# Seven attention loads of a two-layer encoder wait for the first expert dot product

## What was changed

SyncE waits for the first dot of layer 0 before it issues the seven loads. Up to now it issued them as soon as both halves of the layer's input had been added up. Nothing else is moved.

```diff
             sp.wait_ge(x_added, HALVES)
+            sp.wait_ge(dot_done, 1)
             for to, name in ((copies, "copies"), (aq_bias, "aq_bias"), (out_bias_q, "out_bias_q"), (kv_bias, "kv_bias"),
                              (gain_q, "gain_q")):
                 sp.dma_start(to[:], a[name]).then_inc(att_rows_in, DONE)
             for to, name in ((att_bias, "rel_bias"), (mask, "mask")):
                 sp.dma_start(to[:], a[name]).then_inc(att_bias_in, DONE)
```

## The computation

```python
for layer in range(DEPTH):
    h = rmsnorm(x, norm_mix_g[layer])
    x = x + (gmlp_mixer(h, ...) if layer % 2 == 0 else swa_mixer(h, rel_bias, ...))
    h = rmsnorm(x, norm_ffn_g[layer])
    x = x + peer_ffn(h, ...)
return rmsnorm(x, norm_out_g)

# peer_ffn: 8 heads x 16 experts per token
u_sel = jnp.take(u_table, expert, axis=0)      # expert: (T, 128)
v_sel = jnp.take(v_table, expert, axis=0)
act = jax.nn.gelu(jnp.einsum('td,tkd->tk', x, u_sel), approximate=False) * gate
out = jnp.einsum('tk,tkd->td', act, v_sel)
```

## The kernel as it stood

| what | value |
|---|---|
| time before, median of 3 runs | 705.42 us |
| the profiled execution's own time | 704.96 us |
| its span (slowest of 8 cores) | 702.8 us |
| busy: PE, DVE, POOL, ACT | 588.0, 533.6, 321.9, 206.4 us |
| DMA over the span | 279.28 MB, mean 397 GB/s |
| queue of GpSimd's indirect DMAs | 261.37 MB, 90.6% of 16 engines' span |
| queue of the direct loads | 17.45 MB, 7.6% |
| chain that ended last: PE, DMA, DVE, issue | 31%, 28%, 25%, 9% |
| the seven loads | 128 + 4 x 256 + 512 + 64 = 1728 KB, issued at 155.5 to 158.2 us |

### Profiler output for the unedited kernel

One profiled execution on the slowest core, in us unless ns is written; L12 is line 12 of the kernel. 1 busy time (PEld: TensorE's weight loads), 2 busy tenths in 40 slices (PEclk: granted clock), 3 DMA queues, 4 the chain that ended last, 5 costly groups with the idle time before them and its releaser, 6 DMA issues.

```text
span 702.8 us, 7229 instructions; the slowest of 8 cores (656.3 to 702.8 us)
## 1 busy us (share of the span) xinstructions
PE 588.0 (84%) x2132; PEld 284.2 (40%) x2132; DVE 533.6 (76%) x1271; ACT 206.4 (29%) x450; POOL 321.9 (46%) x275
## 2 busy tenths in 40 slices
PE   8999999994999989778786787999986775667776
PEld 4677777773465534223222232333652220011111
DVE  5586799977978778696877969868337879687665
ACT  5586788542031313002020200200432030202002
POOL 6523443255444445455463645456225465444340
PEclk9999999997999999999999999999998898755669
DMA  8999999799999999999999999999997999999995
GB/s 256 319 394 397 422 419 345 301 406 380 420 420 417 421 420 419 420 420 419 420 420 420 421 419 416 419 420 412 422 419 310 421 418 421 418 421 420 419 420 206
DMA packets 44326, 279.28 MB, mean 397 GB/s; under 512 B 6080, under 2 KB 6592, under 8 KB 12928
## 3 DMA queue, kind: packets, MB, share of 16 engines
q0 software_dynamic: 36944, 261.37, 90.6%
q1 hardware_dynamic: 7344, 17.45, 7.6%
HBM read 279.59 MB, written 0.26 MB: 398 GB/s over the span
## 4 chain that ended last, share of the span: by engine, by line
PE 31%; DMA 28%; DVE 25%; issue 9%; ACT 2%; POOL 2%; SPq 1%; POOLq 0%; DVEq 0%; ACTq 0%
DMA uv<-experts,expert 24%; PE ps L1782 10%; DVE gain L1196 7%; DVE w_lo L919 4%; PE ps L1532 3%; PE ps L1496 2%; PE ps L1789 2%; DMA uv<-experts,expert_uv 2%; DVE diag L1231 2%; DMA raw<-stream 2%; PE ps L1498 2%; PE ps L1497 2%; PE ps L1604 2%; PE ps L1647 2%; POOL uv L614 1%
## 5 line engine op out<-in xcount | busy, mean ns | idle before, releaser
L614 POOL DMA_INDIRECT uv<-experts,expert x187 | 227.2, 1215 | 242.0 <-PE ps L1782 129.0
L1782 PE MATMUL ps<-uv,diag 128*128 128x512 f32 (+1 forms) x516 | 246.2, 610 | 50.7 <-DVE diag L1231 49.1
L1196 DVE CUSTOM_DVE_ANT_0 gain<-uv,h_sb 128x1024 f32<-128x1024 f32 x176 | 215.1, 1222 | 51.6 <-DMA uv<-experts,expert 51.2
L1782 PEld LDWEIGHTS ps<-uv,diag 128*128 128x128 f32 (+1 forms) x516 | 88.3, 184 | 187.0 <-DVE diag L1231 110.6
L719 ACT ACTIVATE act_v<-dot 128x1 f32<-128x1 f32 x193 | 39.1, 202 | 364.6 <-DVE dot L1196 360.9
L1789 PE MATMUL ps<-uv,diag 128*64 128x512 f32 x256 | 95.1, 837 | 47.5 <-DVE diag L1231 44.3
L585 POOL DMA_INDIRECT raw<-pairs,pair_row x55 | 68.4, 1244 | 96.9 <-DVE w_lo L919 25.9
L919 DVE TENSOR_TENSOR w_lo<-raw,w_hi 128x1024 fp32r<-128x1024 f32 x72 | 85.2, 1219 | 22.5 <-ACT w_hi L667 22.0
L667 ACT ACTIVATE w_hi<-raw 128x1024 fp32r<-128x1024 f32 x72 | 74.8, 1057 | 27.3 <-PE ps L1498 15.4
L1789 PEld LDWEIGHTS ps<-uv,diag 128*64 128x64 f32 x256 | 15.6, 166 | 120.8 <-DVE diag L1231 113.3
L1231 DVE TENSOR_SCALAR diag<-ident,act_v,gate 128x128 f32<-128x128 f32 x112 | 39.5, 353 | 22.4 <-ACT act_v L719 22.3
(11 more groups left out here) (283 smaller groups left out, 629.4 us busy)
## 6 DMA issues: line engine op xcount, KB each, us to landing
raw<-stream SPq DMA_DIRECT2D x10, 512.0 KB, 10.8
gb<-ln_gb SPq DMA_DIRECT2D x8, 384.0 KB
uv<-experts,expert POOLq DMA_INDIRECT x187
keys<-keys SPq DMA_DIRECT2D x2, 1024.0 KB, 9.4
bias_bc<-bias_rows SPq DMA_DIRECT2D x4, 256.0 KB, 16.6
raw<-pairs,pair_row POOLq DMA_INDIRECT x55, 16.3
ws_rows<-ws_rows SPq DMA_DIRECT2D x1, 768.0 KB
x_sb<-x_win SPq DMA_DIRECT2D x1, 512.0 KB, 4.6
```

Of the source, the lines that this page charges most:

```text
L614: pool.indirect_dma_start(uv[:, uv_at(n), :], None, a[f"experts{layer}"], bass.IndirectOffsetOnAxis(expert[:, col:col + 1], 0), bounds_che ...
L1196: nc.vector.tensor_tensor_reduce(gain[:], uv[:, r, 0:D], rows_of, 1.0, 0.0, ALU.mult, ALU.add, dot[:, s:s + 1]).then_inc(dot_done, 1)
L1782: mm = nc.tensor.matmul(ps[to, ACC + half, :], diag[:, at_diag, cols], uv[:, r, D + half * HALF:D + (half + 1) * HALF], start=s == 0, stop ...
```

## On the chip

New time over old: 1.0030, so close to no change.

The changed kernel takes 707.63 us (median of 20 runs, 706.44 to 708.95), the kernel before 705.55 us (20 runs beside them). The ratio is 1.0030, 95% interval 1.0022 to 1.0037: slower by 2.1 us. One run of the kernel before lay far above its others (722.36 us) and is left out of the ratio.

What follows compares the result with a forecast made beforehand. The prediction took the DMA engines to bound the kernel where the change acts. An idle gap of 2 us less 0.8 us of hidden thin traffic gave +1.2, less slack about +0.8: 706.2 us, range 703.9 to 708.9.

Steps and rivals of the forecast that it cites:

- DMA bounds the kernel there, no byte is removed, so the end moves by what the engines idle or waste: From 175 us to the attention, DMA at 419 to 420 GB/s; 1.77 MB (4.2 us) only moves behind the first dot.
- The gap may run dry for 0 to 4 us, 2 by estimate: Ahead of the first gather at 162.9 us, the queue may run dry and the engines idle: estimate 2 us slower.
- The 1.5 us lost to thin traffic may be hidden among large packets; half of it, 0.8 us, is won: Loss while GpSimd awaits the first indices, at 319 and 263 GB/s; moved loads may hide it, half counted as gain.
- The first gather lands up to 4.2 us sooner, and the loads take that back: Without the loads in its way the first gather gains up to 4.2 us; the loads later take 4.2 us: cancels.
- The byte account: Layer 0's end moves only by what DMA engines idle or waste at the loads' old place against the new one.
- A late mask would hold VectorE, but slots are queued ahead, so nothing: Mask read at 195.4 us, some 25 us after its new issue; nine slots (22 us of transfers) queued ahead, counted as nothing.
- the +0.8 us of the sum: Net slowdown of the whole kernel: +1.2 us from gap and thin traffic, less some slack at the joints.
- +2.0 and -0.8: Idle engines ahead of the first gather, 2 us slower, and thin-traffic loss hidden among large packets, 0.8 us won.
- the 0.4 us of slack that the sum took off: Some slack at the joints, taken off the sum of +1.2 us to leave about +0.8.

## Afterwards

### Why the prediction's range held and its sum was too small

The main cause of the measured 2.1 us (705.55 to 707.63 us) is DMA time lost in layer 0, and it is won back when a gap in the traffic, which the seven loads had filled, is filled again with 512 KB. DMA binds layer 0: 419 to 420 GB/s from 216 to 480 us on every even core, before and after. Lost time is the length of a window times the share by which its rate stays below 420 GB/s. By that measure the change loses 2.08 us more than before (3.25 against 1.16, mean of the four even cores), and layer 0 is 2.1 us longer. Between the last weight pairs, issued at 151.9 us, and the first gather, issued at about 163, there is only a backlog, since GpSimd waits 10.0 us for the first indices. With all seven loads late the backlog ended early, and the rate on the slowest core fell to 152 GB/s at a DMA share of 0.63 from 164 to 166 us. Around this gap the change loses 0.8 us more than before, and behind it, where the loads now run beside gathers, 1.3 us more.

Two runs show the gap's part. With the relative bias alone (512 KB) back in the gap and the other six still late, the kernel took 705.51 us against 705.08 us for the kernel before, where all seven late took 707.16 us against 704.96 us (both with the mask added later, so that nobody waits for it); the 3.37 us of lost time fell by 1.50 us around the gap and by 0.49 us behind it. With all seven loads waiting for the 24th dot, far from the gap, the loss around the gap stayed at 1.87 us, and the kernel took 706.10 us against 705.08 us.

Point by point:

- *DMA bounds the kernel there, no byte is removed, so the end moves by what the engines idle or waste.* Right. With the loads issued at both places, 1.77 MB more in all, layer 0 grew by 4.5 us, 4.2 of them the bytes at 420 GB/s.
- *The gap may run dry for 0 to 4 us, 2 by estimate.* Right in kind, too large: up to 9 us behind the first gather the change loses 1.86 us and the kernel before 1.03, so +0.8 us. The gap was thin before as well. The 1.5 us that the prediction counted as lost there is core 2's, the highest of the four even cores (0.45 to 1.60 us).
- *The 1.5 us lost to thin traffic may be hidden among large packets; half of it, 0.8 us, is won.* This step failed, in sign. The late loads lost time again: +1.26 us between 9 and 53 us behind the first gather. They do so without an empty gap just ahead of them too: 0.51 us with all seven delayed to the 24th dot, where the gathers are steady, 0.50 us with a second copy that went out 17 to 20 us behind the first gather's issue, and 0.72 us with six of them (1216 KB) behind the first dot and the relative bias in the gap. What thinner traffic in the gap wins, 0.5 us around the gap in that last run, is lost again behind it. How much of the 1.26 us the empty gap adds, and how much goes with the place right behind the first dot, no run separates.
- *The first gather lands up to 4.2 us sooner, and the loads take that back.* It landed 5.7 and 6.3 us after its issue on two even cores of the changed kernel, and 9.0 and 9.6 us on two of the kernel before: about 3.3 us sooner. Its dot gained only 1.0 us in the mean of the even cores (1.3 on the slowest), as VectorE was still at the indices. The byte account doesn't hang on it.
- *A late mask would hold VectorE, but slots are queued ahead, so nothing.* Right that it costs nothing, but the wait did come: the mask was issued at 176.0 us on the slowest core, so it had 19 us and not 25 until VectorE wanted it, and it landed after 26.0. The profile would have led elsewhere: the mask's transfer is 4% of the chain that ended last, with a wait of 6.95 us. With the mask alone late, VectorE waited 5.3 to 5.7 us and the kernel took 705.19 us against 704.96 us. From 192 to 204 us, around that wait, its DMA moved 408 to 423 GB/s.
- The forecast was 706.2 us and within 0.2% the likeliest, with 0.37 for slower by more; 707.63 us lies in the range of 703.9 to 708.9. The time came out slower by 0.3%, nearly three times the +0.8 us of the sum. The terms as they were: +0.8 and +1.3 instead of +2.0 and -0.8; the 0.4 us of slack that the sum took off shows in no run. That the sum is off by only 1.3 us is in part luck, for the gap was taken too large and the late loads too small, and the two errors offset each other.

What the late loads lose beside the gathers has a cause that stays open. Their rows are thinner (0.5 to 4 KB beside 8 KB), and the odd cores issue the same loads at the same time: from 174 to 180 us they moved 252 to 277 GB/s in the changed kernel and nothing before. No run moved one without the other. Where the two came apart, with the loads issued twice, the even cores lost 0.25 us (0.04 before) while the odd cores' second copy ran, and 0.36 us (0.05 before) while their own did, so both may have a part.

Open too is the clock: in three of four even cores of the changed kernel's profiled execution the granted clock fell between 510 and 520 us (0.66 in the window below, core 0), and the stretch from the second keys load to layer 1's first gather took 21.7 to 22.0 us instead of 20.5.

```profile
507.00:512.00 5.00, 4.36 (x29) 3.46 (x27) 3.48 (x15) 3.00 (x17) 1.59 (x2) 1.00 1.01 421
512.00:517.00 5.00, 4.33 (x30) 3.21 (x31) 1.92 (x9) 3.00 (x5) 0.48 (x1) 0.66 1.02 419
517.00:522.00 5.00, 5.00 (x47) 3.06 (x44) 0.42 (x1) 0.04 (x1) 0.53 (x1) 1.00 1.02 417
```

It isn't needed for the cause. With all seven late and the mask added in slot 24, no even core of the profiled execution showed it, the mean granted clock of the even cores over the runs that the ratio compares was 0.935, no lower than that of the kernel before (0.933), and that kernel is slower by the same ratio (1.0032). Two of four cores showed it with only the relative bias early, and that kernel is not slower (1.0003). What decides it was not tried. It adds 1.2 to 1.5 us to a single core's profile, so the spans of two single profiles (702.8 and 705.1 us) are no measure of a change this small.

### What to carry to other kernels

Where DMA binds, the gap between two phases is a place for direct loads that aren't needed yet, at least for some of them: the time when one stream of transfers has been issued and the indices of the next aren't there. Ask of a delayed load what will run in its old place. Here 512 KB left in the gap were enough, with the other 1216 KB behind the first dot; the split cost and won nothing that could be measured (1.0003, 0.9993 to 1.0013). A long wait in the chain that ended last is a suspect, not a cause, while the ring behind it keeps the DMA full: look at GB/s in the windows during the wait.

### What the runs showed of the hardware

- Small direct loads land very late beside saturating gathers, and a load's size says little of it: 64 KB took 26.0 us, behind six others on its queue, and the seven together are 1.77 MB, 4.2 us at 420 GB/s. Issued at the old place, ahead of the first gather, the same 64 KB took 23.5 and 24.3 us. By the Trainium skill (DMA: Bandwidth & Descriptors, Queues, rings and completion order) each DMA engine takes turns between the queues it has work for, a packet at a time. The trace agrees in kind: the loads landed between 8.1 and 26.0 us while gathers went on landing.
- The share of a window in which the DMA engines are busy hides slow traffic: it read 1.03 at 378 GB/s and 1.01 at 420. The GB/s have to be read beside it. Around the late loads, with rows of 0.5 to 4 KB beside gathered rows of 8 KB and with the odd cores' loads in flight too, the rate was 358 to 382 GB/s for 4 us. The Trainium skill (Perfetto Trace Analysis, DMA Optimizations) says that transfers under 2 KB carry a marked overhead. No run here shows whether that is the reason: only 192 of the 1728 KB come in rows under 2 KB, and no run changed the row size.
- A stall of VectorE of 5.3 to 5.7 us cost nothing in the median (705.19 against 704.96 us), though TensorE was busy for only 1.7 to 3.8 of the 6 us from 198 to 204 and its granted clock there read 0.52 to 0.88: with the DMA as the bound, both caught up.
